# Token rows straight from the projection in the first mixer, unnormalised q and k in the second

### What is the reference?

```python
# layer 0: q, k, v, o, gates, then q, k, v, g of the retention heads; width 1024
qa, ka, va, oa, ia, fa, qb, kb, vb, gb = split_cols(h @ w_in, AB_SPLITS)
ya, ... = mlstm_scan(qa, ka * DK_A ** -0.5, va, ig, lf, c0, n0, m0)
ya = rmsnorm(ya, norm_a) * sigmoid(oa)
yb, s1 = retention_scan(rotary(qb), rotary(kb) * DK_B ** -0.5, vb, s0)
yb = rmsnorm(yb, norm_b) * silu(gb)
x = x + concat(ya, yb) @ w_out
# layer 1: gated delta rule
qkv, bt, at, gt = split_cols(h @ w_in, C_SPLITS)
q, k, v = split_cols(silu(causal_conv4(qkv)), ...)      # 8 heads of 128 each
q = l2norm(q) * DK_C ** -0.5                            # x * rsqrt(sum(x * x) + 1e-6)
k = l2norm(k)
beta, g = sigmoid(bt), -exp(a_log) * softplus(at + dt_bias)
y, s1 = gdn_scan(q, k, v, beta, g, s0)
x = x + (rmsnorm(y, norm_c) * silu(gt)) @ w_out
# each layer then: 32 experts of width 512, two for each token
x = x + hier_moe(rmsnorm(x, norm_ffn), ...)
```

### What was edited?

In the first mixer the pieces 2 to 7 (v, o and all of the retention heads) are no longer projected transposed: the input tile is stationary, 512 columns of weights move, and the token rows go straight into `tok`. Only k of the mLSTM is still transposed. In the second mixer q and k stay unnormalised and transposed; the sums of their squares come from one-column products of the squared chunks with ones, and the scalars (as logarithms for k) go into the decays, the betas and the epsilon of the head norm. The products of `meanwhile` at those places are left out. `HT` loses its pads (288 columns), so an eviction of a chunk is two instructions, the sample columns apart. Scratch of the first mixer moves out of one expert slot, and that slot's first matrix is issued ahead of the wait for the scratch.

```diff
-BESIDE = [[range(16, 17), range(17, 18), range(18, 19), range(19, 22)],
-          [range(22, 23), range(23, 24), range(0), range(24, 26)],
-          [range(26, 27), range(0), range(0), range(27, 28)]]
+_LOW, _HIGH, _ALL = range(0, 4), range(4, 8), range(8)
+BESIDE = [[[(4, 0, _LOW)], [(4, 0, _HIGH)], [(5, 0, _LOW)], [(5, 0, _HIGH), (6, 0, _ALL), (4, 2, _ALL)]],
+          [[(4, 1, _LOW)], [(4, 1, _HIGH)], [], [(5, 2, _ALL), (5, 1, _ALL)]],
+          [[(6, 2, _ALL), (6, 1, _LOW)], [], [], [(6, 1, _HIGH)]]]
...
+        tok = [TM[:, 8:32, :]] + [zf[:, o:o + 3072].rearrange("p (c n) -> p c n", n=P) for o in (2352, 5424)]
...
+            def to_tokens_c(t, groups):
+
+                c = COL[t]
+                for g in groups:
+                    lane = lanes[g % 2]
+                    bank = lane.open(pe)
+                    for j in range(4):
+                        last = flip(bank[:, j * P:j * P + P], zT[:, 4 * g + j, c:c + P], P)
+                    lane.close(last)
+
+            def head_sums(q):
+
+                E["sq_ready"].wait(pe)
+                if q == 0:
+                    side.open(pe)
+                bank = banks[6 + side.filled % 2]
+                for t in range(2):
+                    for j in range(4):
+                        o = 16 * t + 4 * q + j
+                        last = mm(bank[:, o:o + 1], squared[:, j, P * t:P * t + P], ones[:, 0:1])
+                if q == 3:
+                    side.close(last)
+                else:
+                    E["sq_used"].mark(last)
...
+            units = [None]
+
+            def project_tokens(work):
+
+                for p, t, steps in work:
+                    units[0] = project_gates(t, p, steps, units[0])
...
-                for c in range(1, 16):
+                for c in range(1, 8):
                     project(c, L1)
                     if c == 4:
                         cumulate(4)
+                project_tokens([(p, t, _ALL) for p in (2, 3) for t in (0, 2, 1)])
                 const_in.wait(pe, 16)
 
                 E["z_ready"].wait(pe)
                 for t in range(TILES):
                     n, c = N_TOK[t], COL[t]
                     beside = BESIDE[t]
-                    to_tokens(t, (1, 2, 3))
+                    bank = L1.open(pe)
+                    for j in range(4):
+                        last = flip(bank[:n, j * P:j * P + P], zT[:, 4 + j, c:c + n], P)
+                    L1.close(last)
                     row_broadcast(n)
-                    for ch in beside[0]:
-                        project(ch, background)
+                    project_tokens(beside[0])
...
+                    if c == 6:
+                        E["gm_ready"].wait(pe)
+                        bank = L0.open(pe)
+                        L0.close(mm(bank[:, 0:16], ident[:, P - 1:P].to_broadcast([P, P]), bcum[:, 0:16]))
+                    if c >= 9 and c % 4 == 1:
+                        head_sums((c - 9) // 4)
                 project_gates(0, 6, range(KT), None)
-                E["z_ready"].wait(pe)
                 n = P
                 for t in range(2):
                     c = COL[t]
-                    if not t:
-                        sample_tokens(0)
-                    to_tokens(t, range(6))
+                    for f in range(2):
...
+                        row_broadcast(n, L0, src=(tmp, Sm)[f])
+                    to_tokens_c(t, (2, 3))
                     if t:
-                        for k in range(5):
+                        to_tokens_c(t, (4, 5))
+                        extra_free.append((L1.full.sem, L1.full.made))
+                        for k in range(6):
                             output_part(0, k)
                     else:
+                        sample_tokens(0)
+                        E["z_ready"].wait(pe)
                         sample_tokens(1)
                         sample_scalars()
-                    meanwhile(0 if t else 12, L1)
-                    for i, base in enumerate((0, 4, 8, 12)):
-                        E["qkn_ready"].wait(pe)
-                        lane = lanes[i % 2]
-                        bank = lane.open(pe)
-                        for h in range(4):
-                            last = flip(bank[:, h * P:h * P + n], TM[:n, base + h, :], n)
-                        lane.close(last)
-                        if t and not i:
-                            extra_free.append((lane.full.sem, lane.full.made))
-                    if t:
-                        output_part(0, 5)
-                    E["qkT_dve"].wait(pe)
-                    E["qkT_act"].wait(pe)
-                    last_row(t, 8)
-                    if not t:
+                        to_tokens_c(t, (4, 5))
                         sample_decay()
-                    for f in range(2):
-                        meanwhile(0 if f else 4, L1)
-                        row_broadcast(n, L0, src=(tmp, Sm)[f])
-                    if not t:
                         sample_flip_qk()
                     gates = None
                     for f in range(2):
                         bank = L0.open(pe)
                         for h in range(4):
-                            last = mm(bank[:n, h * P:h * P + n], kT[f][:, h, :n], kT[f][:, h, :n])
+                            k_ = zT[:, 8 + 4 * f + h, c:c + n]
...
-                do(nc.scalar.activation(zT[:, c, :], bank[:, 0:COLS], func, scale=scale), lane.taken)
+                do(nc.scalar.activation(zT[:, c, PAD:PAD + 2 * P], bank[:, 0:2 * P], func, scale=scale))
+                do(nc.scalar.activation(zT[:, c, COL[2]:], bank[:, 2 * P:N_ALL], func, scale=scale), lane.taken)
...
+                def take_tokens(work):
+
+                    for p, t, steps in work:
+                        if steps[-1] < KT - 1:
+                            continue
+                        n, first = N_TOK[t], 4 * (p - 2)
+                        func = {3: ACT.Sigmoid, 7: ACT.Silu}.get(p, ACT.Copy)
+                        bank = background.take(act)
+                        if t < 2:
+                            do(nc.scalar.activation(tok[t][:n, first:first + 4, :], heads4(bank[:n, :]), func),
+                               background.taken)
+                        else:
+                            for q in range(4):
+                                do(nc.scalar.activation(tok[t][:n, first + q, :], bank[32 * q:32 * q + n, 0:P], func),
+                                   background.taken if q == 3 else None)
...
+                        if q < 4:
+                            if q:
+                                E["sq_used"].wait(act)
+                            do(nc.scalar.activation(squared, zT[:, 4 * q:4 * q + 4, PAD:PAD + 2 * P], ACT.Square),
+                               E["sq_ready"])
+                E["exp_in"].wait(act)
+                do(nc.scalar.activation(ss_log, ss_eps, ACT.Ln))
+                do(nc.scalar.activation(half2(inv_k), half2(ss_log)[:, :, 8:16], ACT.Exp, scale=-0.5))
+                E["exp_out"].mark(act.nop())
...
-                        qk = TM[:n, 8 * g:8 * g + 4, :]
-                        tt(tmp[:n], qk, qk, ALU.mult)
-                        red(hss[:n, 8 * g:8 * g + 4], tmp[:n], event=E["hss_dve"])
...
-                        E["hrs_ready"].wait(dve)
-                        if g == 0:
-                            ts(hrs[:n, 0:8], hrs[:n, 0:8], float(P) ** -0.5)
-                        for i in (2 * g, 2 * g + 1):
-                            qk = TM[:n, 4 * i:4 * i + 4, :]
-                            tt(qk, qk, bc_last(hrs[:n, 4 * i:4 * i + 4], P), ALU.mult)
-                            signal(E["qkn_ready"])
...
+            def head_scalars(a3):
+
+                b, end, k_ = half2(bcum[:, 0:16]), half2(b_end), half2(log_k)
+                ein_ = half2(c_ein)
+                ts(k_, half2(ss_log)[:, :, 8:16], -0.5)
+                tt(a3[:, 0:2, :], a3[:, 0:2, :], k_, ALU.add)
+                tt(beta_k, beta[:, 0:16], inv_k, ALU.mult)
+                ts(half2(eps_q), half2(ss_eps)[:, :, 0:8], EPS * P)
+                cp(ein_[:, :, 0:8], b)
+                tt(ein_[:, :, 24:32], b, k_, ALU.add)
+                tt(ein_[:, :, 8:16], end, b, ALU.subtract)
+                tt(ein_[:, :, 8:16], ein_[:, :, 8:16], k_, ALU.add)
+                cp(ein_[:, :, 16:24], end, E["ein_ready"])
+
+            def diags_of(a3, t):
+
+                for f in range(2):
+                    tt((tmp, Sm)[f], bc_mid(ident, 4), bc_last(a3[:, t, 4 * f:4 * f + 4], P), ALU.mult,
+                       E["diag_ready"])
...
                     first(2, 1)
+                else:
+                    first(0, 2)
                 sp.wait_ge(*scratch_free[l])
-                first(0, 2)
+                if l:
+                    first(0, 2)
                 first(1, 0)
...
```

(106 more changed lines are left out.)

168 lines of the change are left out of this document (70 added, 98 removed).

### What did one profiled run look like?

The page is one execution under the profiler, slowest core; times in us unless marked ns, Lnnn a source line. Parts: engine busy times, 40 slices in busy tenths (PEclk is TensorE's granted clock), DMA queues, the critical chain, the costliest instruction groups (busy, mean ns, idle before and its releaser), DMA issues.

```text
span 1541.5 us, 35561 instructions
## 1 busy us (share of the span) xinstructions
PE 1335.9 (87%) x15680; PEld 893.0 (58%) x15680; DVE 499.5 (32%) x1282; ACT 246.2 (16%) x631; POOL 69.9 (5%) x107
## 2 busy tenths in 40 slices
PE   8998879999987888988799888888999888798785
PEld 6776654756554554545477667556556555455453
DVE  1033444521321321321344745553322232132132
ACT  2122111301100100100311312323101010010011
POOL 2000000200000000000200101101000000000000
PEclk9999898999999999999999998999999999999999
DMA  9743111999999999999833200038899999999996
GB/s 293 143 87 115 62 55 30 410 421 406 428 429 429 429 429 429 429 429 429 262 109 130 91 4 15 1 125 327 324 400 428 429 429 429 428 429 428 429 428 260
DMA packets 53002, 454.00 MB, mean 295 GB/s; under 512 B 5552, under 2 KB 6096, under 8 KB 28352
## 3 DMA queue, kind: packets, MB, share of 16 engines
q1 hardware_dynamic: 51024, 448.35, 72.0%
q0 software_dynamic: 1904, 4.58, 1.1%
HBM read 449.55 MB, written 3.35 MB: 294 GB/s over the span
## 4 chain that ended last, share of the span: by engine, by line
PE 69%; DMA 19%; DVE 8%; issue 3%; ACT 2%; POOL 0%; DVEq 0%; SPq 0%; ACTq 0%; POOLq 0%
PE bank L312 66%; DMA W<-in_moe_w_up 17%; PE bank L315 3%; DVE zT L2085 1%; DVE zT L2080 1%; DVE HN L1393 1%; DMA W<-in_conv_state 1%; DVE zT L2090 1%; DVE HN L1413 1%; DVE TM L1393 1%; DMA X<-in_x_prompt 0%; ACT TM L1134 0%; DVE W L1393 0%; DVE W L1413 0%; DVE X L1393 0%
## 5 line engine op out<-in xcount | busy, mean ns | idle before, releaser
L312 PE MATMUL bank<-W,zT 128*32 128x128 f32 (+2 forms) x10304 | 660.4, 404 | 90.1 <-DMA W<-in_moe_w_gate 32.8
L312 PEld LDWEIGHTS bank<-W,zT 128*32 128x32 f32 (+1 forms) x10304 | 390.1, 125 | 326.6 <-DMA W<-in_moe_w_gate 43.4
L312 PE MATMUL bank<-HT,W 128*128 128x294 f32 x896 | 230.5, 417 | 3.7 <-ACT zT L1139 2.8
L312 PEld LDWEIGHTS bank<-HT,W 128*128 128x128 f32 x896 | 171.0, 192 | 58.6 <-issue 4.0
L2080 DVE TENSOR_TENSOR zT<-zT,bank 128x128 f32<-128x128 f32 x64 | 18.5, 289 | 465.3 <-PE bank L312 465.3
L1366 ACT COPY zT<-bank 32x256 f32<-32x256 f32 x128 | 46.9, 366 | 448.8 <-PE bank L312 447.3
L2090 DVE COPY zT<-bank 32x256 f32<-32x256 f32 x128 | 53.3, 416 | 137.1 <-PE bank L312 135.1
L312 PE MATMUL bank<-zT,HN 128*128 128x128 f32 x768 | 91.1, 278 | 0.3 <-DVE zT L2037 0.3
L312 PEld LDWEIGHTS bank<-zT,HN 128*128 128x128 f32 x768 | 87.2, 192 | 6.8 <-issue 5.8
L312 PE MATMUL bank<-zT,HT 128*128 128x512 f32 (+1 forms) x256 | 67.9, 496 | 16.6 <-DVE zT L2090 16.6
L315 PE MATMUL bank<-const,zT 128*128 128x128 f32 (+3 forms) x204 | 40.5, 301 | 31.5 <-DVE zT L2080 28.1
(11 more groups left out here) (270 smaller groups left out, 942.9 us busy)
## 6 DMA issues: line engine op xcount, KB each, us to landing
W<-in_moe_w_down SPq DMA_DIRECT2D x64, 2048.0 KB, 23.3
W<-in_moe_w_gate SPq DMA_DIRECT2D x62, 2048.0 KB, 21.4
W<-in_moe_w_up SPq DMA_DIRECT2D x62, 2048.0 KB, 22.7
W<-in_ab_w_in SPq DMA_DIRECT2D x8, 2048.0 KB, 14.4
W<-in_c_w_in SPq DMA_DIRECT2D x8, 2048.0 KB, 16.9
W<-in_ab_w_out SPq DMA_DIRECT2D x2, 2048.0 KB, 7.7
TM<-in_moe_w_gate SPq DMA_DIRECT2D x2, 2048.0 KB, 23.5
zT<-in_moe_w_up SPq DMA_DIRECT2D x2, 2048.0 KB, 22.0
```

The costliest lines, as they stand in the source:

```text
L312: return nc.tensor.matmul(out, lhsT, rhs, start=start, stop=stop)
```

### How long did it take before?

| | |
|---|---|
| time, median of 3 (range) | 1543.37 us (1537.92 to 1546.45) |
| profiled execution: time, span | 1543.3 us, 1541.5 us |
| mean granted clock of TensorE | 0.969 |
| busy share PE, PEld, DVE, ACT, POOL | 87%, 58%, 32%, 16%, 5% |
| chain that ended last, by engine | PE 69%, DMA 19%, DVE 8%, issue 3%, ACT 2% |
| HBM | 454.00 MB by DMA, mean 295 GB/s |

### Did it help?

| | before | after |
|---|---|---|
| time, median of 4 (range) | 1542.45 us (1537.92 to 1546.45) | 1517.26 us (1511.95 to 1519.42) |
| profiled execution: time, span | 1543.3 us, 1541.5 us | 1517.37 us, 1515.5 us |
| busy PE, DVE, ACT | 1335.9, 499.5, 246.2 us | 1319.7, 476.4, 248.4 us |
| mean granted clock | 0.969 | 0.969 |

A forecast was written before the change was run, and what follows sets the result against it. TensorE was taken to bound both mixers and the weight stream the expert stages. First mixer's waits 8, early load 3 and second mixer 11 us summed to 22 us, so 1521 us, range 1503 to 1538.

The forecast's parts named there:

- A mixer that ends earlier moves the end by the same time: Expert stages: weights stream once a mixer frees its slots, so an earlier mixer end moves stream and kernel end equally.
- TensorE's waits for evictions in the first mixer: First mixer's two loops: TensorE idles an estimated 25 us behind transposes' evictions; a third should go, 8 us.
- Six of eight weight pieces as token rows: First mixer's projection: 18.0 instead of 16.5 us a piece, 9 us more for six, against 9 us of transposes removed.
- A 2 MB load that starts earlier: First experts' free slot: 2 MB loads in an idle stretch, worth up to 5 us of stream, taken as 3 us.
- The doubt in the prediction: First experts may not release slots fast enough to use all of the early load's up to 5 us.
- The second mixer, 11 us: Second mixer: 6 us of transposes and 8 and 5 us in the tiles' chains go, 8 us of head sums come.
- strongest way to slower: Head sums and longer token rows cost in full, VectorE's chains stay, TensorE's clock falls without fillers: 1554 us; slower 0.08.

### Why was the prediction right in its sum and wrong in its parts?

The main cause of the 25 us is the first mixer: transposing the projected heads and, above all, evicting these transposes and waiting for the evictions. With the 72 transposes, their 18 evictions and the waits put back, unread, beside the new projection, the kernel took 1538.5 us, 21.3 of the 25.2 us. With the transposes alone it took 1523.9 us, 6.6 us. The evictions and waits are therefore worth about 15 us, more than the transposes cost TensorE. By the trace the first mixer ended 26.2 us earlier, and the expert stage behind it, which the weight stream bounds, kept its length (454.2 and 454.3 us).

- **A mixer that ends earlier moves the end by the same time.** Right: 26.2 us at the first experts' start, 26.0 us in the span.
- **TensorE's waits for evictions in the first mixer, some 25 us, shrink by 8 us.** Right in size for the idle time of TensorE: 25.5 us became 16.6 us. The mechanism is more than an eviction's latency. The old order had VectorE wait for ScalarE's copies before it wrote the diagonal from which the next tile's decay is broadcast; without them it writes it during the tile before. At the start of the second tile the broadcast started 0.93 us after the last transposes of the tile before, where the kernel before took 3.71 us, 1.71 of them idle for that diagonal.
- **Six of eight weight pieces as token rows cost 9 us more, as much as the 72 transposes that go, so that TensorE's own work stays level.** This step failed, and it hid the transposes' gain. The prediction took 0.494 us a record from the same products in the second mixer, for the gates (they took 0.495 there in the kernel after too); in the first mixer 192 such records took 87.8 us, 0.457 each, and the 384 narrow ones of the sample tile 11.7 us. A piece cost 16.6 us, the same as four transposed chunks had cost (132.8 us for eight pieces). With the 288 columns the whole projection became 1.5 us shorter (131.3 against 132.8 us) where 8 us longer were forecast. The transposes' own time, 6.6 us by the run with them alone, was thus not cancelled but gained.
- **Nothing was forecast for the clock.** In the first mixer the mean granted clock rose from 0.93 to 0.95 of 2.4 GHz. TensorE's busy time fell by 17.3 us, of which the projection accounts for 1.5 and the transposes for 6.6 (the busy time that they added when put back alone). The clock can account for at most some 6.6 us of the remaining 9 (0.07 x 265.7 = 18.6 us against 0.05 x 239.6 = 12.0 us). The evictions and waits seem to bring the lower clock with them: put back on top of the transposes they lengthened the first mixer by 16.0 us, 10.1 idle and 5.9 busy, while the granted clock fell from 0.96 to 0.94 (0.06 x 263.1 - 0.04 x 247.1 = 5.9 us). No run isolates that share.
- **A 2 MB load that starts earlier, in a slot of the experts that became free, 3 us.** By the trace too much, by the times open. With the early load put back behind the scratch the kernel took 1519.1 us, with overlapping intervals that exclude neither 0 nor 3 us, and the first expert stage took 1.0 us more. The doubt in the prediction was the right one: the first experts don't release slots fast enough, and the stream moved 246 instead of 433 GB/s in a window where it waits for them.
- **The second mixer, 11 us: 8 and 5 us of waiting and 6 us of transposes go, 8 us of head sums come.** This step failed: its part is worth 0.7 us, since the kernel with the old second mixer took 1517.9 us. By the landmarks of the two profiles:

| stretch of the second mixer | before | after | change | forecast |
|---|---|---|---|---|
| its start to the projection | 30.86 | 32.35 | +1.5 | 0 |
| projection, with the head sums | 89.01 | 94.75 | +5.7 | +8 |
| to the first tile's block scores | 38.32 | 35.04 | -3.3 | -11 |
| to the second tile's block scores | 98.57 | 92.51 | -6.1 | -8 |
| to the second experts | 76.79 | 79.15 | +2.4 | 0 |

(The forecast's 6 us of transposes are halved between the tiles.) The head sums, one-column products that add up the squares of q and k, were priced nearly rightly: with 48 of their 64 records left out the projection was 5.4 us shorter. The first tile's chain was not: normalising is gone, but its logarithm and exponential came in ahead of the masks, with a table load of 1.28 us each. The Trainium skill, "ScalarE: Activation LUTs", section "Table sets: the hidden batching unit", says that a logarithm followed by an exponential needs one load, as one set has both. This trace differs, with a load at 843.03 ahead of the logarithm and one at 844.58 ahead of the exponential; the measurement decides. With the last convolution moved into that wait the block scores came 2.5 us earlier behind the projection, yet the time was 1516.8 us, the same within its interval.

The granted clock took part of this gain back. From the projection's end to the first tile's block scores, before and after (us, busy by engine, granted clock, DMA share, GB/s):

```profile
859.79:898.11 38.32, 32.93 (x228) 21.34 (x226) 23.51 (x58) 17.36 (x51) 6.45 (x7) 0.96 0.16 57
```

```profile
840.91:875.95 35.04, 28.35 (x170) 17.32 (x168) 15.97 (x47) 17.27 (x38) 1.83 (x3) 0.85 0.18 63
```

TensorE idles 6.7 us there instead of 5.4, and its clock is 0.85 instead of 0.96, worth at most some 3.7 us (0.15 x 35.0 - 0.04 x 38.3): eight transposes and 48 small products behind them took 1.97 and 2.79 us there, and 1.09 and 1.52 us in the run with the convolution moved. Over the whole second mixer the clock fell from 0.96 to 0.94, at most some 7 us (0.06 x 333.8 - 0.04 x 333.6 = 6.7). The prediction had this as its strongest way to slower: without the products that nobody reads TensorE falls to the lower clock in its gaps. These rows fit that, but no run puts those products back alone, and the clock varied from profile to profile (0.93 to 0.95 in five with the new second mixer, 0.95 and 0.96 in two with the old). The +1.5 and +2.4 us hold stretches at a lower granted clock too (0.50 from 728 to 732 us and 0.60 from 1016 to 1020 us, in the second of which the kernel before had the full clock). The new second mixer took 329.1 to 336.5 us in four profiles; that the clock is the whole of these 3.9 us was not isolated.

So the sum was near, 22 for 25 us, by luck: an undersized first mixer (11 for 26) and an oversized second (11 for 0) made up for each other.

### What carries over to other kernels?

Count a transpose not by its time on TensorE alone but by its eviction and by what waits behind it on the other engines: here the evictions and waits were worth 14.7 us, the transposes 6.6. A product's layout can save both for nothing, as the token rows cost what the transposed chunks had cost. And a chain that is shortened pays only by what its replacement leaves: here the sums came into a stretch full of TensorE work (5.4 us for 48 records), the logarithm and exponential with their table loads came ahead of the masks, and the granted clock in the shortened stretch was 0.85 instead of 0.96.

### What did the runs show of the hardware?

- One-column products with a fresh stationary operand cost 0.115 us a record (64 in 7.4 us), though the products around them move 288 columns, and they add to a full stretch in full: 48 fewer gave 5.4 us.
- ScalarE's table loads took 1.28 us, and the next activation started 0.02 us behind one (844.33 after 843.03 + 1.28). The Trainium skill, "ScalarE: Activation LUTs", section "What ACT_TABLE_LOAD costs", has 1283 ns for the load, with which the trace agrees, and 1380 ns for a drain at each switch, of which this trace shows nothing.
- Between four profiles of the same second mixer its length differed by 7 us (329.1 to 336.5).
